# First-layer tiles split inside routing instead of ahead of it, and routing's merge with one instruction a slot

### Which function is being tuned?

```python
s1 = einsum('lhk,hnk->lhn', q[..., :128], k1); s2 = einsum('lhk,hnk->lhn', q[..., 128:], k2)
v1, i1 = top_k(s1, 16); v2, i2 = top_k(s2, 16)          # retrieval
cand = (v1[..., :, None] + v2[..., None, :]).reshape(L, 8, 256)
best, flat = top_k(cand, 16)                            # routing
expert = row * 128 + col; gate = softmax(best)
act = gelu(einsum('lhkd,ld->lhk', u_tab[expert], xr))   # first layer
return einsum('lhk,lhkd->ld', gate * act, v_tab[expert])# value layer
```

### What does the change do?

The split of routing's 80 first-layer tiles moves into routing: ScalarE writes the high part of tile j+2 after tile j, VectorE the low parts, one split between each two of its steps (4 in a token tile, 7 in a merge). The tiles are loaded raw (512 KB) instead of split (1024 KB). GpSimd writes the zeros beside retrieval, from a tile of 1024 columns, in 96 transfers instead of 32, and waits for them at routing's start. A merge is 128 instructions of 128x128 that compare, multiply and sum by their accumulator, instead of 24 of 128x2048. Routing takes 350 scatters in place of 320, and by the end of the hidden phase 500 are done in place of 460.

```diff
-ZERO_COLS = 3072
+ZERO_COLS = 1024
-CHUNK_SLOTS = 16
-EXP_AT = (3, 7, 18, 29, 40, 51, 62, 73, 77)
-SCATTER_FROM, ROUTE_SCATTERS = 17, 320
-HIDDEN_SCATTERS = 460
+SAME_ROWS = 8
+TILE_SPLITS, MERGE_SPLITS = 4, 7
+SCATTER_FROM, ROUTE_SCATTERS = 17, 350
+HIDDEN_SCATTERS = 500
-FIRST_SPLITS = 54
...
 # input_projection, gpsimd
-                presplit.load(pool, 0)
-                for j in range(FIRST_SPLITS):
-                    if j + 1 < FIRST_SPLITS:
-                        presplit.load(pool, j + 1)
-                    presplit.split(pool, j)
-                    presplit.store(pool, j)
...
 # attention_phase, sync
-                presplit.load(sp, 0)
-                for j in range(presplit.tiles):
-                    if j + 1 < presplit.tiles:
-                        presplit.load(sp, j + 1)
-                    presplit.store(sp, j)
                 for p in range(2, PAIRS):
                     sp.wait_ge(pv_done, 4 + JN * (p - 1))
                     inputs.load(sp, p, p % 2)
-                presplit.end(sp)
...
 # retrieval_phase, gpsimd (in attention_phase before, with split(pool, j) behind it)
+                nc.gpsimd.memset(zeros, 0.0).then_inc(zeros_cleared, 1)
+                pool.wait_ge(zeros_cleared, 1)
+                for a in range(ZERO_DMAS):
+                    pool.dma_start(gates[a], zeros).then_inc(zeroed, 16)
                 for j in range(EARLY_RETRIEVE):
                     early.split_low(nc.gpsimd, pool, j)
...
 # routing_phase
-        early = ReadyHidden(nc, t, sb, ps, sem, x_hi, x_lo, EARLY_RETRIEVE, EARLY_ROUTE)
+        early = Hidden(nc, t, sb, ps, sem, x_hi, x_lo, EARLY_RETRIEVE, EARLY_ROUTE)
             @block.scalar
+                early.split_high(act, 0)
+                early.split_high(act, 1)
                 for j in range(EARLY_ROUTE):
                     for n in range(ND):
                         early.activate(act, j, n)
+                    if j + 2 < EARLY_ROUTE:
+                        early.split_high(act, j + 2)
...
             @block.gpsimd
+                pool.wait_ge(zeroed, 16 * ZERO_DMAS)
...
             @block.vector
+                def split():
+                    if splits[0] < EARLY_ROUTE:
+                        early.split_low(nc.vector, dve, splits[0])
+                        splits[0] += 1
 # tile(i, at): split() after the sums of candidates, after "shifted", after "half", after the reduce to "rows"
                 def merge(i):
-                    wide = [P, CHUNK_SLOTS, HK]
-                    for c in range(0, CHUNKS_OF, 2):
...
-                        for u, slots in pair:
-                            last = nc.vector.tensor_tensor(same[:, u], expert[:, i].unsqueeze(1).to_broadcast(wide),
-                                                           expert[:, i, slots].unsqueeze(2).to_broadcast(wide), ALU.is_equal)
...
-                            last = nc.vector.tensor_tensor(same[:, u], same[:, u], routes.gate[:, i].unsqueeze(1).to_broadcast(wide), ALU.mult)
...
-                            nc.vector.tensor_reduce(routes.merged[:, i, slots], same[:, u], AX.X, ALU.add).then_inc(routes.merged_ready, 1)
+                    for slot in range(HK):
+                        if slot % (HK // MERGE_SPLITS) == 0 and slot < MERGE_SPLITS * (HK // MERGE_SPLITS):
+                            split()
+                        row = same[:, slot % SAME_ROWS]
+                        if i or slot >= SAME_ROWS:
+                            dve.wait_ge(routes.merged_ready, HK * i + slot - SAME_ROWS + 1)
+                        nc.vector.scalar_tensor_tensor(row, expert[:, i], expert[:, i, slot:slot + 1], routes.gate[:, i],
+                                                       ALU.is_equal, ALU.mult,
+                                                       accum_out=routes.merged[:, i, slot:slot + 1]).then_inc(routes.merged_ready, 1)
```

More of the change, by code:

```diff
@@ L74 @@
 VB = 4
-ZERO_COLS = 3072
+ZERO_COLS = 1024
 ZERO_DMAS = KEYS * P * DENSE // (P * ZERO_COLS)
-CHUNK_SLOTS = 16
-CHUNKS_OF = HK // CHUNK_SLOTS
-EXP_AT = (3, 7, 18, 29, 40, 51, 62, 73, 77)
-SCATTER_FROM, ROUTE_SCATTERS = 17, 320
-HIDDEN_SCATTERS = 460
+SAME_ROWS = 8
+TILE_SPLITS, MERGE_SPLITS = 4, 7
+SCATTER_FROM, ROUTE_SCATTERS = 17, 350
+HIDDEN_SCATTERS = 500
 HIDDEN_UNITS, FIRST_PASS_UNITS = 104, 80
-FIRST_SPLITS = 54
 def credit(engine, sem, n):
@@ L247, in spread, with input_projection @@
     return last
-def input_projection(nc, consts, x_hi, x_lo, dt_raw, conv_wb, conv, gate, t, raw):
+def input_projection(nc, consts, x_hi, x_lo, dt_raw, conv_wb, conv, gate, t):
     STEPS = TAPS + 1
@@ L275, in input_projection @@
             sem("past_landed"), sem("cleared"), sem("convolved"), sem("silu_done"), sem("tails_stored"))
-        presplit = Presplit(nc, t, sb, sem, raw, 0, FIRST_SPLITS)
         pairs, conv_pairs, own_pairs = IN_TILES // 2, CONV_TILES // 2, (CONV_TILES + Z_TILES) // 2
@@ L814, in load, with attention_phase @@
                      t["past_v"][bass.ds(p, 1)].rearrange("a p b d -> (a p) (b d)")).then_inc(landed, 16)
-def attention_phase(nc, consts, t, inputs, mixed, zeros, raw, zeroed):
+def attention_phase(nc, consts, t, inputs, mixed):
     jobs = attention_jobs()
@@ L837, in attention_phase @@
         const_landed = sem("const_landed")
-        cleared, zeros_cleared = sem("cleared"), sem("zeros_cleared")
+        cleared = sem("cleared")
         scaled, v_turned, v_copied = sem("scaled"), sem("v_turned"), sem("v_copied")
@@ L843, in attention_phase @@
             sem("sums_ready"), sem("w_ready"), sem("pv_done"), sem("o_copied"), sem("dve_step"), sem("passed"))
-        presplit = Presplit(nc, t, sb, sem, raw, FIRST_SPLITS, EARLY_ROUTE - FIRST_SPLITS)
         def keys_of(job):
@@ L868, in _ @@
                 nc.gpsimd.memset(q_diag[:], 0.0).then_inc(cleared, 1)
[L869 to L875, removed]
             @block.scalar
@@ L1261, in held, with retrieval_phase @@
     dve.sem_inc(passed, 1)
-def retrieval_phase(nc, t, x_hi, x_lo, w_q, keys, top_v, top_i):
+def retrieval_phase(nc, t, x_hi, x_lo, w_q, keys, top_v, top_i, zeros, zeroed):
     with phase(nc, "retrieve") as (sb, ps, sem, blk):
@@ L1285, in retrieval_phase @@
         pairs = HALVES // 2
+        zeros_cleared = sem("zeros_cleared")
         with blk as block:
@@ L1311, in _ @@
                 nc.gpsimd.memset(best_i[:, TILES - 1], 0).then_inc(cleared, 1)
+                nc.gpsimd.memset(zeros, 0.0).then_inc(zeros_cleared, 1)
+                pool.wait_ge(zeros_cleared, 1)
+                gates = t["gates"].rearrange("c r l -> (c r l)").rearrange("(a p f) -> a p f", p=P, f=ZERO_COLS)
+                for a in range(ZERO_DMAS):
+                    pool.dma_start(gates[a], zeros).then_inc(zeroed, 16)
                 for j in range(EARLY_RETRIEVE):
@@ L1484, in multiply @@
         project(self.nc, self.acc[:, n, :NBD], self.hi[:, j % 2], self.lo[:, j % 2], self.x_hi, self.x_lo, n, NBD).then_inc(self.products, 1)
[L1487 to L1511, removed]
@@ L1514 @@
[L1514 to L1545, removed]
@@ L1582, in issue @@
             if k == 0:
-                pool.wait_ge(self.routes.merged_ready, CHUNKS_OF * (i + 1))
+                pool.wait_ge(self.routes.merged_ready, HK * (i + 1))
                 if h:
@@ L1674, in spread_evenly, with routing_phase @@
     return [total * (i + 1) // steps - total * i // steps for i in range(steps)]
-def routing_phase(nc, consts, t, x_hi, x_lo, top_v, top_i, routes, scatter):
+def routing_phase(nc, consts, t, x_hi, x_lo, top_v, top_i, routes, scatter, mixed, zeroed):
     with phase(nc, "route") as (sb, ps, sem, blk):
@@ L1688, in routing_phase @@
         rows, expert = sb("rows", [P, 2, HK]), sb("expert", [P, DENSE_TILES, HK])
-        same = sb("same", [P, 2, CHUNK_SLOTS, HK])
+        same = mixed[:, 1, :SAME_ROWS * HK].rearrange("p (s k) -> p s k", s=SAME_ROWS)
         shifted = sb("shifted", [P, PEER_HEADS, TOPK])
         total = sb("total", [P, PEER_HEADS])
-        early = ReadyHidden(nc, t, sb, ps, sem, x_hi, x_lo, EARLY_RETRIEVE, EARLY_ROUTE)
+        early = Hidden(nc, t, sb, ps, sem, x_hi, x_lo, EARLY_RETRIEVE, EARLY_ROUTE)
         passed = sem("passed")
@@ L1695, in routing_phase @@
         step, maxed, exp_done, ids_landed = sem("step"), sem("maxed"), sem("exp_done"), sem("ids_landed")
-        exps = [EXP_AT[i] for i in range(TILES)]
+        exps = [2 + TILE_SPLITS * i + MERGE_SPLITS * min(max(i - 1, 0), DENSE_TILES) for i in range(TILES)]
         route_scatters = [0] * SCATTER_FROM + spread_evenly(ROUTE_SCATTERS, EARLY_ROUTE - SCATTER_FROM)
-        def dense_at(q):
-            return q // CHUNKS_OF, q % CHUNKS_OF * CHUNK_SLOTS
         with blk as block:
@@ L1743, in _ @@
                 steps = [0]
+                splits = [0]
+                def split():
+                    if splits[0] < EARLY_ROUTE:
+                        early.split_low(nc.vector, dve, splits[0])
+                        splits[0] += 1
```

(39 more changed lines are left out.)

### Where does the old version spend its time?

How to read it: one execution, slowest core, us unless ns; L and a number is a source line. 1 busy time by engine, 2 the same in 40 slices (tenths; PEclk the granted TensorE clock), 3 DMA queues, 4 the chain that set the end, 5 groups by cost and what they waited for, 6 DMA issues and landing times. The chain is left out here.

```text
span 3781.4 us, 47421 instructions
## 1 busy us (share of the span) xinstructions
PE 3369.7 (89%) x16719; PEld 2864.2 (76%) x16719; DVE 2618.3 (69%) x4637; ACT 1100.3 (29%) x2170; POOL 1839.8 (49%) x1390
## 2 busy tenths in 40 slices
PE   5997789799989989999997999969988886979898
PEld 4996654344679989999997998958777775767666
DVE  4911744444339889999995777758777767979895
ACT  2321223344322211111112222224333333433343
POOL 4877033400000001788885778858878873333320
PEclk8998868888899999999998999989999998999999
DMA  5798269800311135555555999989999988999995
GB/s 189 289 364 309 88 282 420 324 23 1 106 53 44 38 114 176 170 169 172 176 174 188 352 349 357 366 311 347 322 325 321 318 297 332 394 387 395 393 383 180
DMA packets 281862, 945.34 MB, mean 250 GB/s; under 512 B 54432, under 2 KB 155936, under 8 KB 218688
## 3 DMA queue, kind: packets, MB, share of 16 engines
q1 hardware_dynamic: 193728, 498.58, 37.7%
q0 software_dynamic: 86208, 437.73, 30.8%
q10 hardware_dynamic: 1728, 6.49, 0.4%
HBM read 742.76 MB, written 199.45 MB: 249 GB/s over the span
## 5 line engine op out<-in xcount | busy, mean ns | idle before, releaser
L1586 POOL DMA_INDIRECT scratch_gates<-routes_merged,routes_at x768 | 1024.2, 1334 | 626.4 <-DVE routes_merged L1818 364.2
L2044 PE MATMUL val_acc<-n_hi 128*128 128x512 f32 x1536 | 623.6, 406 | 165.1 <-DVE n_lo L2079 160.9
L2046 PE MATMUL val_acc<-n_hi,n_lo 128*128 128x512 f32 x1536 | 612.8, 399 | 0.0
L2045 PE MATMUL val_acc<-n_lo,n_hi 128*128 128x512 f32 x1536 | 612.7, 399 | 0.0
L1633 POOL DMA_INDIRECT sparse_rows<-in_uv_rows,routes_at x256 | 370.0, 1445 | 403.2 <-DVE mixed L1667 344.6
L1644 DVE CUSTOM_DVE_ANT_0 sparse_rows<-sparse_rows,mixed 128x1024 f32<-128x1024 f32 x288 | 350.3, 1221 | 230.3 <-DMA sparse_rows<-in_uv_rows,routes_at 208.8
L2044 PEld LDWEIGHTS val_acc<-n_hi 128*128 128x128 f32 x1536 | 297.7, 194 | 264.6 <-DVE n_lo L2068 179.6
L123 PE MATMUL route_hidden<-n_hi,route_u_both 128*128 128x384 f32 x1280 | 432.5, 338 | 11.6 <-DMA route_u_both<-scratch_u_split 11.6
L124 PE MATMUL route_hidden<-n_lo,route_u_both 128*128 128x384 f32 x1280 | 434.3, 339 | 0.0
L125 PE MATMUL route_hidden<-n_hi,route_u_both 128*128 128x384 f32 x1280 | 432.8, 338 | 0.0
L1667 DVE SCALAR_TENSOR_TENSOR mixed<-sparse_rows,sparse_coef,mixed 128x1024 f32<-128x1024 f32 x288 | 364.1, 1281 | 21.9 <-ACT sparse_coef L1658 21.9
(11 more groups left out here) (292 smaller groups left out, 6284.5 us busy)
## 6 DMA issues: line engine op xcount, KB each, us to landing
val_v_raw<-in_v_rows SPq DMA_DIRECT2D x256, 512.0 KB, 6.3
route_u_both<-scratch_u_split SPq DMA_DIRECT2D x80, 1024.0 KB, 5.6
scratch_u_split<-inproj_u_both POOLq DMA_DIRECT2D x54, 1024.0 KB, 5.3
scratch_gates<-gate POOLq DMA_DIRECT2D x32, 1536.0 KB, 79.6
val_gate<-scratch_gates SPq DMA_DIRECT2D x256, 192.0 KB, 6.3
val_coef<-scratch_hidden SPq DMA_DIRECT2D x256, 192.0 KB, 7.0
scratch_hidden<-route_hidden_out SPq DMA_DIRECT2D x160, 192.0 KB
mixed<-in_peer_u POOLq DMA_DIRECT2D x54, 512.0 KB, 6.3
```

Of the source, the lines that this page charges most:

```text
L1586: pool.indirect_dma_start(self.t["gates"].rearrange("c r (l o) -> (c r l) o", o=1), bass.IndirectOffsetOnAxis(ap=self.routes.at[:, i, slot ...
L2044: nc.tensor.matmul(out, c_hi[:, s, tok], v_hi[:, s, to], start=(j == 0), stop=False)
L2045: nc.tensor.matmul(out, c_hi[:, s, tok], v_lo[:, s, to], start=False, stop=False)
L2046: last = nc.tensor.matmul(out, c_lo[:, s, tok], v_hi[:, s, to], start=False, stop=(j == KEYS - 1))
```

### What were the times without the change?

| | us |
|---|---|
| median of 3 runs | 3776.85 (3775.64 to 3788.5) |
| profiled execution | 3783.17 |
| its span | 3781.4 |
| TensorE busy | 3369.7 |
| VectorE busy | 2618.3 |
| GpSimd busy | 1839.8 |
| ScalarE busy | 1100.3 |

### What was expected?

TensorE was taken to bound the kernel in routing, with VectorE nearly full too. The terms 105 - 18 - 32 + 10 - 55 + 10 gave +20 us: 3797 us, range 3740 to 3860.

### What happened to the run time?

New time over old: 0.9869, so faster.

The changed kernel takes 3732.8 us (median of 4 runs, 3722.66 to 3742.78) against 3782.68 us for the kernel before beside it (4 runs, 3775.64 to 3789.7): 0.9869 of the time, 95% interval 0.9844 to 0.9893, so about 50 us less.

The account below looks back on a forecast made before the run.

Parts of the forecast that it names:

- Routing, forecast +105 us: Routing: low splits added to VectorE, now in step with TensorE, stall TensorE about 105 us in all.
- the price of a merging instruction: VectorE in routing: each of a merge's 128 short instructions takes 0.36 to 0.42 us, so 46 to 54 us a merge.
- strongest way to the other side: Merging instruction near 0.3 us, stalls under 65 us, GpSimd's full 66 us back in the value pass: about 3745 us.
- the count of stalls: Routing: uneven steps between VectorE's splits stall TensorE 8 to 14 us per tile of tokens.
- The two long gaps between splits: VectorE in routing: 15 to 16 us around the top-8 instructions, the other near 15 us, against 8.46 us of TensorE work.
- The value phase, forecast -55: First value pass: forty scatters leave it, where GpSimd still works while TensorE waits; about -55 us.
- the hidden phase, forecast +10: Hidden phase: it takes ten more scatters, +10 us.
- The projection's end, forecast -18: Input projection's end: GpSimd's splits no longer hold it, where TensorE sat idle; -18 us.
- Attention, forecast -32: Attention: pair 2 no longer waits for its inputs behind the splits, and contention falls; -32 us.
- Retrieval, forecast +10: Retrieval: zeros written beside it slow its weight loads, +10 us.

### Why was the prediction wrong?

It forecast 3797 us, slower; the kernel takes 3732.8 us, faster by 1.3%. Of its terms, one was far off, and that one set the sign: with routing at its measured +41 us in place of +105, the forecast's own sum would have been -44 us in place of +20.

- **What made the kernel faster.** GpSimd's work had been on the path in three places (the first value pass, the input projection's end, attention), and the change took it off. With the scatter counts of before put back alone the kernel took 3770.6 us, 37.8 more than the changed one; with the split ahead put back, unused, 3777.8 us, 45.0 more; with the zeros back beside attention 3738.0 us, 5 more and within the spread. Against the 83 us of the first two stands routing, 41 us longer: that leaves 42 of the 50 us measured, and the other 8 are not explained.
- **Routing, forecast +105 us, was +41 (697.2 to 738.2).** The forecast reckoned that the short merge saves VectorE at most 50 us against 98 us of added splits, so that VectorE has more work and stalls TensorE. The step that failed: the price of a merging instruction, "0.36 to 0.42 us", from the mean duration in a row of a like instruction (343 ns). That row also said 24 of them in 6.7 us of busy time, 279 ns each. Recorded durations of neighbours overlap; what a stream of instructions costs is busy time over count. In the trace slots start 0.273 us apart, so a merge takes 35 us and not 46 to 54. VectorE therefore had less work in routing than before (597.3 against 614.0 us), where the forecast said more. With the old wide merge in the changed kernel routing took 778.5 us, 81 above before, and the kernel 3779.4 us: the short instruction is worth 40 us in routing, and without it no gain is left. The prediction had named this as its strongest way to the other side (a merging instruction near 0.3 us, stalls under 65 us, about 3745 us).
- **The rest of that term, at least 24 us of 64,** is the count of stalls, 8 to 14 us a token tile. The two long gaps between splits measured 13.6 and 15.0 us; the part of each beyond TensorE's 8.46 us a tile adds up to 11.7 us, within that range, but TensorE lost only 34.7 us in all. The tile that VectorE is ahead, behind a short merge, covered the first gap almost wholly (a wait of 0.2 us), and the second cost 3.4 us and not 6.5. So TensorE did wait in the gaps that the forecast named, but almost only in one of the two, and there for half of the excess. The same misreading is in the first gap: the top-8 instructions were counted at 0.41 us, and eight of them run in 2.71 us, 0.34 each, so it is 13.6 us and not 15 to 16. Two things were not counted: beside the stalls the granted clock is 0.98, and the same 3840 matmuls are busy 690 us against 677 at 1.00; and the stage's tail is 6.6 us shorter, because GpSimd ends its scatters earlier.
- **The price by columns.** The Trainium skill, Vector Engine (DVE) Microarchitecture Reference, section 5.2 Measured stream behaviour on trn2, gives built-in one- and two-source instructions 1.0417 ns a column and about 75 ns each after queue overlap. As an estimate from that page of the Trainium skill a 256-column top-8 instruction is 342 ns, and the trace agrees (339 ns). The same estimate for 128 columns is 208 ns; there the trace differs: the merging instruction, whose accumulator is read as well, starts every 273 ns, and the measurement decides.
- **The value phase, forecast -55, was -54.7, and the hidden phase, forecast +10, +14.5.** GpSimd paces the first value pass: it has 0.3 us of idle between instructions, and the pass took 1.57 to 1.63 us for each of its 383, 343 and 383 instructions in three kernels (before, changed, scatter counts put back). The pass became 51 us shorter, and with the forty scatters put back 44 of them were lost again; of the whole phase's 54.7 us they explain 45.8. That the forecast was met to 0.3 us is luck.
- **The projection's end, forecast -18, was -27 (326.8 to 299.4).** Right in kind: the pause behind the last matmul fell from 30.0 to 6.9 us, and the matmuls ended 5 us sooner. With the split ahead put back the pause is there again (33 us).
- **Attention, forecast -32, was -32.3 in the profile; the reasons were half told, and the match is partly luck.** The splits slowed VectorE (211.2 to 187.4 us for the same 467 instructions): with the split ahead put back, and no late inputs, attention took 16.7 us more than the 450.9 us of two other kernels with the same attention code. Pair 2's inputs came late, which cost some 6 us (14.7 us of TensorE idle, where the changed kernel has 8.4). That took the zeros and the splits together; either alone does not bring it. The other 10 us are the clock of the profiled run, 441.3 us at 0.85 against those 450.9 us at 0.83.
- **Retrieval, forecast +10, was +1.5.** Its weight loads landed in 8.4 us in place of 3.6 (medians), but TensorE's wait for the split weights stayed at 10 us in all.

### What carries over to other kernels?

For a stream of short instructions on one engine, divide a row's busy time by its count; the mean duration counts the overlap twice, here 343 ns for 279. An engine that looks half idle can still set a stage's length: look for the stage in which its instructions and their fixed gaps fill the time, as GpSimd's did in the first value pass and at the projection's end. When work moves onto an engine that another one waits for tile by tile, look at the longest gap between its deliveries and at the time it has to get ahead again: with the same gaps of 13.6 and 15.0 us, TensorE idled 34.7 us behind a merge of 35 us and 55 us behind one of 54 us.

### What did the runs show of the hardware?

- The same scan and attention code ran at granted clocks of 0.79 and 0.85 in the profile of the changed kernel (565.0 us together) and 0.75 and 0.83 in that of the kernel with the scatters put back (580.3 us); a spread of 15 us in code that is the same in both. The changed kernel's two pairs of times, 19 us apart, may be the same; that was not tried.
- Which of VectorE's instructions GpSimd's splits slow depends on where the operands lie. In attention, before and after, a maximum of 128x512 with one operand in PSUM, and an addition of the same shape from two SBUF tiles:

```profile
L1044 DVE TENSOR_TENSOR sb_softplus<-sb_z,sb_e 128x512 f32<-128x512 f32 x56 | 38.1, 681 | 0.1
...
L1060 DVE TENSOR_TENSOR sb_later<-sb_later,sb_softplus 128x512 f32<-128x512 f32 x24 | 20.4, 852 | 3.0
```

```profile
L1019 DVE TENSOR_TENSOR sb_softplus<-sb_z,sb_e 128x512 f32<-128x512 f32 x56 | 38.1, 681 | 0.1
...
L1035 DVE TENSOR_TENSOR sb_later<-sb_later,sb_softplus 128x512 f32<-128x512 f32 x24 | 16.6, 693 | 3.0
```

The first stays at 681 ns, the second falls from 852 to 693 ns; with the splits put back, unused, they are 681 and 853 ns. The Trainium skill, SBUF — State Buffer, section SBUF: two separate sides, says that a VectorE instruction with two SBUF inputs shares a port pair with a GpSimd instruction that reads SBUF, and that the one which starts first makes the other wait; these rows agree.
- TensorE loses to a stall more than its length: with 55 us of idle in routing (the wide merge) the granted clock was 0.95 and the 3840 matmuls were busy 33 us longer than at 1.00. In the changed kernel it stood at 0.50, the lower of its two levels (1.2 GHz), between 1584.7 and 1587.9 us, just behind the wait of 3.36 us that ended at 1583.5 us, and at 1.00 again from 1589 us.
- GpSimd's scatters in routing took longer beside the wide merge than beside the short one: 1.39 us on average in the kernel before (320 of them), 1.15 in the changed kernel (350), and 1.37 again with the wide merge put back (350). So beside routing's matmuls the changed kernel did 350 in 402.5 us of GpSimd, where the kernel before did 317 in 441.7, and they ended ahead of routing's last matmul. Why is not shown.
